# Token-major dilated values, a three-pass output projection and single-pass root spreads in a two-block transformer kernel

### What does this kernel compute?

```python
# block 1: window attention and gated delta net, joined by one output projection
mix = jnp.concatenate([attn_o, dn_o], axis=-1) @ w_out[l]      # 512x1024 @ 1024x1024
x = x + _rms_norm(mix, g_mix_post[l])
...
# block 2, layer 0: three dilated attentions (g) over 16 heads of 64
qkv = (u @ w_qkv).reshape(b, s, N_DIL, 3, N_HEADS, HEAD_DIM)
for g in range(N_DIL):
    q = rope(rms_norm(qkv[:, :, g, 0], q_gain[g]))
    k = rope(rms_norm(qkv[:, :, g, 1], k_gain[g]))
    o, lse = dilated_attention(q, k, qkv[:, :, g, 2], DIL_WINDOWS[g], DIL_RATES[g])
...
# block 2, layer 1: queries of the sparse attention, normalised per head of 64
q = rms_norm(qg[..., :hdim].reshape(b, s, N_HEADS, HEAD_DIM), q_gain)
```

### What does the change do?

The weights of the first output projection are laid out by tile and go through the split in three passes; half of its input is split in the stage before, and sums that stood around its products move between them. The dilated values are projected with tokens over partitions: four blocks of 128 tokens, each 384 columns wide (three groups), straight into the layout that the attention reads; the transposes go, the queries and keys of all groups come first, and the second group's square sums move from point 18 to point 16. The sparse queries' roots are split in two parts on VectorE, turned by four transposes, copied by ScalarE and spread by four matmuls of 512 columns; the first spread moves behind the eighth query tile.

```diff
-        "w_in": w_in, "w_out": slabs_of(x["w_out"][0]), "w_ckv": slabs_of(x["w_ckv"][0]),
+        "w_in": w_in, "w_out": slabs_by_tile(x["w_out"][0]), "w_ckv": slabs_of(x["w_ckv"][0]),
...
@@ pe_dilated
-            def turn_values(g):
-                pe.wait_ge(v_ready, e.nth(v_ready))
-                t = e.give(tp, e.tp)
-                for b in range(NB):
-                    mm = pe.transpose(turn_bank[t][:, b * P:(b + 1) * P], d_vt[g % 2][:, b * P:(b + 1) * P], ident)
-                mm.then_inc(tp.full[t], 1)
...
-                    if m in (8, 18, 26):
+                    if m in (8, 16, 26):
                         sums()
-                    if m in (22, 23):
-                        turn_values(m - 22)
...
-            for t in range(9):
+            for t in range(6):
...
+            e.slab.next()
+            ps = []
+            for b in range(NB):
+                s = e.give(e.S, e.sc)
+                out, tokens = e.S.bank[s][:, 0:3 * P], slice(b * P, (b + 1) * P)
+                for kt in range(KT):
+                    if b == 0 and kt % 2 == 0:
+                        ps.append(e.take(part, e.part))
+                    p, w = ps[kt // 2], slice(kt % 2 * 3 * P, (kt % 2 + 1) * 3 * P)
+                    mm = pe.matmul(out, x_hi[:, kt, tokens], w_hi[p][:, w], start=kt == 0, stop=False)
...
+                    pe.matmul(out, x_lo[:, kt, tokens], w_hi[p][:, w], start=False, stop=False)
+                    mm = pe.matmul(out, x_hi[:, kt, tokens], w_lo[p][:, w], start=False, stop=kt == KT - 1)
+                    if b == NB - 1 and kt in (1, 3, 5):
+                        mm.then_inc(part.free[p], 1)
+                    if kt == KT - 1:
+                        mm.then_inc(e.S.full[s], 1)
+                    if b == 0 and kt % 2 == 1:
+                        between(18 + kt // 2)
+            e.owed = ps[-1]
+            between(26)
@@ act_dilated
+            def value_blocks():
...
+                    for b in range(NB):
+                        s = e.take(e.S, e.sc)
+                        x = act.activation(d_v[:, :, b, :], e.S.bank[s][:, 0:3 * P].rearrange("p (g d) -> p g d", g=3),
+                                           ACT.Copy)
+                        if b == NB - 1:
+                            x.then_inc(v_ready, 1)
+                        act.drain().then_inc(e.S.free[s], 1)
...
+            value_blocks()
             if not project:
                 return
-            values_turned(0)
             act_table(e, ACT.Sqrt)
-            swap_in(2, 1)
-            values_turned(1)
             w_hi_part(12)
             w_hi_part(13)
-            value_tile(2)
             act.wait_ge(cols_kept, e.nth(cols_kept))
             act.activation(root, root, ACT.Sqrt, scale=1.0 / HALF, bias=small[:, 120:121]).then_inc(rooted, 1)
+            act.drain()
             act_table(e, ACT.Exp)
             w_hi_part(14)
@@ pe_run, first output projection
-            pe_slab(e, range(4), KT, 512, lambda k: y[:, k, :])
...
-            pe_slab(e, range(4), KT, 512, lambda k: y[:, k, :], between={1: spread_mem})
+            pe_parts(e, PARTS, KT, x_hi, x_lo, x_lo_ready, between={3: sum_mem})
+            pe_parts(e, PARTS, KT, x_hi, x_lo, between={1: spread_mem})
+            pe_settle(e)
@@ pe_run, sparse queries
-            pe.wait_ge(inverted, e.nth(inverted))
+            pe_turn_roots(e, e.A, e.acc)
+            pe_tile_parts(e)
             for j in range(4):
-                pe_spread(e, NB, 2, j)
-            pe_tile_parts(e)
+                pe_spread_rows(e, e.A, e.acc, rows_sparse, j)
...
@@ act_delta
-            act_square(e, y[:, 4:8, :], 4)
+            act.activation(f_t[:, 0:4, :], y[:, 4:8, :], ACT.Square).then_inc(squared, 1)
+            act_w_hi(e, 0, D)
+            for k in range(4):
+                act.activation(x_hi[:, k, :], y[:, k, :], ACT.Copy).then_inc(x_hi_ready, 1)
             act_root(e, 16, 1.0 / P)
...
@@ dve_run, first output projection
+                if k >= 2:
+                    dve_sum_square(e, k - 1)
+                if k == 4:
+                    mem_norm()
+                if k in (2, 3, 5, 6):
+                    dve_ada(e, 2)
+
+            dve_linear_parts(e, y, 1, out_tile, first=4, ahead=0)
```

More of the change, by code:

```diff
@@ L210, in weight_stream @@
     w_in = np.concatenate([slabs_by_tile(w_in[:, :20 * P]), ends[None]], 0)
-    qkv = x["a_w_qkv_2"][0].reshape(D, 3, 3, PAIRS, P).transpose(0, 3, 1, 2, 4).reshape(D, -1)
+    qkv = x["a_w_qkv_2"][0].reshape(D, 3, 3, PAIRS, P).transpose(0, 3, 1, 2, 4)
+    qk = slabs_of(qkv[:, :, :, 0:2].reshape(D, -1), P).reshape(PAIRS, 2, 3, P, D).transpose(0, 1, 3, 2, 4)
+    v = slabs_of(qkv[:, :, :, 2].reshape(D, -1), 3 * P).reshape(PAIRS, 1, P, 3 * D)
+    qkv = np.concatenate([qk.reshape(PAIRS, 2, P, 3 * D), v], 1).reshape(-1, P, 3 * D)
     w_kv = x["w_kv_2"].reshape(D, 3, 2, P)
@@ L221, in weight_stream @@
     parts = {
-        "w_in": w_in, "w_out": slabs_of(x["w_out"][0]), "w_ckv": slabs_of(x["w_ckv"][0]),
+        "w_in": w_in, "w_out": slabs_by_tile(x["w_out"][0]), "w_ckv": slabs_of(x["w_ckv"][0]),
         "w_cq": slabs_by_tile(x["w_cq"][0]), "w_co": slabs_by_tile(x["w_co"][0]),
-        "qkv": slabs_of(qkv, P).reshape(-1, 3, P, D).transpose(0, 2, 1, 3).reshape(-1, P, 3 * D), "a_w_o": slabs_by_tile(x["a_w_o_2"][0]),
+        "qkv": qkv, "a_w_o": slabs_by_tile(x["a_w_o_2"][0]),
         "w_kv": w_kv, "w_v": values, "phi": phi1, "phi2": phi2[None],
@@ L849, in pe_product, with pe_parts @@
             return pe.matmul(out, w_lo[p][:, w], hi, start=False, stop=last)
-        def pe_parts(e, tiles, nkt, hi, lo, ready=None, late=None, by_tile=False):
+        def pe_parts(e, tiles, nkt, hi, lo, ready=None, late=None, by_tile=False, between={}):
             pe = e.eng
@@ L873, in pe_parts @@
                     e.owed = p
+                if t in between:
+                    between[t]()
         def pe_parts_opening(e, hi, lo):
@@ L1074, in act_copy, with act_linear_parts @@
             e.eng.activation(dst, bank[s][:, 0:width], ACT.Copy, scale=scale).then_inc(e.A.free[s], 1)
-        def act_linear_parts(e, src, made, tile, table=None, first=0):
+        def act_linear_parts(e, src, made, tile, table=None, first=0, ahead=PARTS - 1):
             act = e.eng
@@ L1088, in act_linear_parts @@
                 tile(k)
-                if k < KT - 1:
+                if k < PARTS + ahead:
                     act_w_hi(e, k % PARTS, D)
@@ L1208, in act_ffn, with dve_invert @@
                 e.acc.pos += KT
-        def dve_invert(e, cols, factor=1.0, some=None):
+        def dve_invert(e, cols, factor=1.0, some=None, parts=None):
             dve = e.eng
@@ L1218, in dve_invert @@
                 r = dve.tensor_scalar(inv[:, 0:some], inv[:, 0:some], factor, None, ALU.mult)
-            r.then_inc(inverted, 1)
+            if parts is None:
+                r.then_inc(inverted, 1)
+            else:
+                e.link(r, dve_step)
+                parts(inv[:, 0:cols])
         def dve_add_normed(e, src, gain, after=None):
@@ L1236, in dve_add_normed, with dve_linear_parts @@
             e.seat(fresh).pos += KT
-        def dve_linear_parts(e, src, made, tile, first=0):
+        def dve_linear_parts(e, src, made, tile, first=0, ahead=PARTS - 1):
             dve = e.eng
@@ L1509, in two_blocks @@
         ada_bufs = [[cut(keep, 2048, D), cut(tables, 2688, D), cut(work, 11848, D)],
-                    [*(cut(keep, D * i, D) for i in range(3)), cut(work, 13696, D), cut(tables, 2688, D)],
+                    [*(cut(keep, D * i, D) for i in range(3)), cut(work, 14336, D), cut(tables, 2688, D)],
                     [cut(keep, D * i, D) for i in range(3)]]
@@ L1738, in pe_delta @@
             pe_stay_busy(e, 10)
-            pe_cols(e, sq, 4, NB, False, 1, 6)
+            pe_cols(e, f_t, 4, NB, False, 1, 6)
             for j in range(4):
@@ L1897, in dve_delta @@
             e.stage_end("delta")
+            dve_w_lo(e, 0, D)
+            for k in range(4):
+                dve.wait_ge(x_hi_ready, e.nth(x_hi_ready))
+                tt(x_lo[:, k, :], y[:, k, :], x_hi[:, k, :].bitcast(F32), ALU.subtract).then_inc(x_lo_ready, 1)
             dve_invert(e, 16)
@@ L1926, in window_units @@
             return units
[L1928 to L1931, removed]
+        x_q = cut(work, 4096, KT, S)
+        x_buffers = [cut(work, 10240 + MEM * i, MEM) for i in range(3)], [cut(work, 11008 + MEM * i, MEM) for i in range(2)]
+        x_k = cut(work, 8192, KT, MEM)
+        x_v = cut(work, 12288, 2, D)
         mem_in = cut(work, 8192, KT, MEM)
         mem_n = cut(work, 10240, KT, MEM)
-        mem_sq = sq[:, 0:4, :].rearrange("p a (b c) -> p (a b) c", b=2)
+        mem_sq = cut(work, 12288, KT, MEM)
         def cross_units():
@@ L1951, in two_blocks @@
         d_qk = [[[cut(work, 8192 + 1024 * par + S * x, S) for x in range(2)],
```

(106 more changed lines are left out.)

### Where does the old version spend its time?

The page is one execution under the profiler, slowest core; times in us unless marked ns, Lnnn a source line. Parts: engine busy times, 40 slices in busy tenths (PEclk is TensorE's granted clock), DMA queues, the critical chain, the costliest instruction groups (busy, mean ns, idle before and its releaser), DMA issues.

```text
span 3817.0 us, 49898 instructions
## 1 busy us (share of the span) xinstructions
PE 3641.2 (95%) x19260; PEld 2943.6 (77%) x19260; DVE 1911.6 (50%) x3886; ACT 1423.2 (37%) x2522; POOL 107.3 (3%) x183
## 2 busy tenths in 40 slices
PE   7989999999999999999999989999899998889999
PEld 6779956788887888777777768888788886678887
DVE  6756735555455545455555544333433345764332
ACT  3251212432233222455656543223332234863222
POOL 0000000010001000000000000000000000000000
PEclk9989999999998999999999989999899999999999
DMA  6200025235543554211111112222223221012222
GB/s 242 94 1 1 1 104 222 94 117 181 179 173 117 180 191 147 71 68 62 50 51 51 71 54 91 88 108 89 90 83 108 80 75 45 2 45 83 88 94 77
DMA packets 47157, 359.74 MB, mean 94 GB/s; under 512 B 5216, under 2 KB 5600, under 8 KB 28128
## 3 DMA queue, kind: packets, MB, share of 16 engines
q1 hardware_dynamic: 23472, 269.31, 19.3%
q0 software_dynamic: 23472, 87.50, 6.8%
HBM read 354.69 MB, written 2.10 MB: 93 GB/s over the span
## 4 chain that ended last, share of the span: by engine, by line
PE 84%; DVE 8%; issue 3%; ACT 3%; DVEq 1%; DMA 0%; PEld 0%; ACTq 0%; PEldq 0%; POOL 0%; SPq 0%; POOLq 0%
PE bank L843 22%; PE bank L849 21%; PE bank L848 21%; PE bank L1677 5%; PE bank L805 2%; PE bank L2003 1%; PE bank L982 1%; PE bank L2020 1%; PE bank L1991 1%; PE bank L2476 1%; PE bank L2443 1%; PE bank L1979 1%; DVE w_lo_sb L1278 1%; PE bank L823 1%; PE bank L2465 1%
## 5 line engine op out<-in xcount | busy, mean ns | idle before, releaser
L843 PE MATMUL bank<-x_hi_sb,w_hi_sb 128*128 128x512 f32 x2872 | 1147.2, 399 | 49.8 <-DVE w_lo_sb L1278 15.2
L849 PE MATMUL bank<-x_hi_sb,w_lo_sb 128*128 128x512 f32 x2872 | 1124.9, 392 | 0.0
L848 PE MATMUL bank<-x_lo_sb,w_hi_sb 128*128 128x512 f32 x2872 | 1124.6, 392 | 0.0
L843 PEld LDWEIGHTS bank<-x_hi_sb,w_hi_sb 128*128 128x128 f32 x2872 | 542.2, 189 | 197.9 <-issue 62.1
L1101 ACT ACTIVATE w_hi_sb<-slab_sb 128x1024 fp32r<-128x1024 f32 (+2 forms) x547 | 498.8, 936 | 508.6 <-PE bank L843 321.1
L1278 DVE TENSOR_TENSOR w_lo_sb<-slab_sb,w_hi_sb 128x1024 fp32r<-128x1024 f32 (+2 forms) x547 | 571.2, 1076 | 182.5 <-ACT w_hi_sb L1101 167.2
L849 PEld LDWEIGHTS bank<-x_hi_sb,w_lo_sb 128*128 128x128 f32 x2872 | 542.2, 189 | 117.0
L848 PEld LDWEIGHTS bank<-x_lo_sb,w_hi_sb 128*128 128x128 f32 x2872 | 542.9, 189 | 106.6
L1444 DVE TENSOR_TENSOR hid_sb<-silu_gate_sb,bank 128x512 f32<-128x512 f32 x110 | 75.6, 687 | 602.4 <-PE bank L849 602.4
L843 PE MATMUL bank<-hid_hi_sb,w_hi_sb 128*128 128x512 f32 x880 | 342.8, 390 | 0.0
L849 PE MATMUL bank<-hid_hi_sb,w_lo_sb 128*128 128x512 f32 x880 | 342.6, 389 | 0.0
(11 more groups left out here) (360 smaller groups left out, 3837.7 us busy)
## 6 DMA issues: line engine op xcount, KB each, us to landing
slab_sb<-weights SPq DMA_DIRECT2D x79, 2048.0 KB, 7.9
keep_sb<-ada POOLq DMA_DIRECT2D x133, 512.0 KB, 4.5
slab_sb<-weights SPq DMA_DIRECT2D x44, 1536.0 KB, 6.5
slab_sb<-weights SPq DMA_DIRECT2D x20, 1280.0 KB, 6.0
tables_sb<-ada POOLq DMA_DIRECT2D x14, 512.0 KB, 6.6
work_sb<-ada POOLq DMA_DIRECT2D x13, 512.0 KB, 7.6
h_sb<-x SPq DMA_DIRECT2D x4, 512.0 KB, 6.4
out<-h_sb SPq DMA_DIRECT2D x8, 256.0 KB, 2.0
```

Source lines behind the costliest of these rows:

```text
L843: mm = pe.matmul(out, w_hi[p][:, w], hi, start=first, stop=False)
L848: pe.matmul(out, w_hi[p][:, w], lo, start=False, stop=False)
L849: return pe.matmul(out, w_lo[p][:, w], hi, start=False, stop=last)
```

### How long did it take before?

| what | value |
| --- | --- |
| median of 3 runs | 3819.65 us (3818.27 to 3820.21) |
| profiled execution, its time / its span | 3818.83 us / 3817.0 us |
| TensorE busy | 3641.2 us, 95% of the span |
| VectorE busy | 1911.6 us, 50% |
| ScalarE busy | 1423.2 us, 37% |
| mean granted TensorE clock | 0.977 |
| chain that ended last, by engine | PE 84%, DVE 8%, issue 3%, ACT 3% |

### Faster or slower?

Change in run time: +0.52%.

The changed kernel takes 3838.45 us (median of 6 runs, 3831.56 to 3844.86); the kernel before takes 3818.84 us (6 runs, 3817.64 to 3820.21). The ratio is 1.0052, with a 95% interval of 1.0042 to 1.0062: slower by about 20 us, where 3806 us was forecast.

The account below looks back on a forecast made before the run. TensorE, busy for 95% of the span, was taken as the bound. From 3819.65 us, 11 for the output projection and 3 for the roots came off and 1 for the dilated values was added: about 3806 us, range 3793 to 3816.

Parts of the forecast that it names:

- The boundary wait: Between pairs in the dilated stage: next weight parts come about 4 us late, square sums cover 1.7, leaving about 2.2 us.
- the price of that wait: Dilated stage: the new wait of about 2.2 us at 7 boundaries was counted as a loss of 15 us.
- the transposes' 14 us: Dilated values: three sets of four transposes per pair go, up to 0.66 us a set; 1.7 us over 8 pairs, 14 us.
- The first output projection: Its two slabs, 55.4 us as plain fp32, take some 43.5 us in three passes; gain about 11 us.
- the second half of the input: First output projection: 1 us left for splitting the half of the input not split in the stage before.
- The sparse queries' roots: First spread of 3.71 us becomes four transposes and four products, about 1.3 us; second gains less; 3 us counted.
- The strongest way to slower: Pair boundaries: wait of 5 us rather than 2.2, roots' chain running late, adds 20 us; time 3826 us.

### Why was the prediction wrong?

**The main cause.** The kernel is slower because, at each of the seven boundaries between two pairs of heads, TensorE waits 2.2 us for the next pair's first weight parts and then runs at half its clock: the granted clock falls to 0.50 within the wait or at its end and stays there for between 3 and 7 us. The four token blocks that now compute a pair's values hold all four weight parts until the last block, and ScalarE starts the next two only behind that block's copy and a table load of 1.28 us. With the two high parts made ahead of that copy, and nothing else altered, the kernel took 3812.99 us instead of 3838.45 us. That is 25 us, more than the whole loss of 20 us.

**The boundary wait: seen, and sized right.** The prediction derived this wait from the order of ScalarE's work and gave it 2.2 us at 7 boundaries, 15 us. The trace has 15.6 us in 7 waits.

**One step that failed: the price of that wait.** The prediction put the boundary at the 15 us of the wait itself and left out what TensorE does afterwards. The granted clock was 1.00 up to the wait and 0.50 behind it, so the next pair's first products started 0.43 us apart and not 0.23. Nine matmuls without use in the wait, with the parts as late as ever, kept the clock at 1.00 and took the kernel from 3838.45 to 3826.85 us: the clock is worth about 12 us, nearly as much as the wait. The Trainium skill, page "TensorE: Matmul & The Clock Gate", section "HAM oscillation — how this bites in real kernels", describes a kernel in which a wait between groups of matmuls sends the engine back to its low clock, so that each group starts slow. The waits of its example are longer than the 2.2 us here; the trace agrees on what follows them, with 0.50 at all seven boundaries.

**The larger step that failed: the transposes' 14 us.** The prediction expected the twelve transposes of a pair to come back as 14 us, which would make the dilated part even. They did not. With the boundary repaired as above, the dilated stage took 709.0 us in the profile, 3.2 us more than the 705.8 us of before, so this step alone is off by some 17 us, where the boundary's price is off by some 13 (the repair took 28.4 us off the stage in the profiles, against 15).

The transposes were worth less to begin with. The prediction took the duration of a set, 0.66 us, where the next product starts 0.42 us after the set does (1717.04 to 1717.46 us). That is some 10 us over 24 sets, and not 14.

The new order takes this back. The first token block takes the four weight parts of its slab one after another, two tiles of the input each, and waits for them: 12.5 us in 16 waits over the stage, where all waits for parts had come to 6.6 us before. The narrower products lose some 2.6 us over eight pairs: 0.1735 us from start to start for 384 columns against 0.227 us for 512, so 96 of them take 16.66 us and 72 of the others 16.34 us. And in the first pair, which has no attention to run in between, two of the waits (2.6 and 1.7 us) are followed by a clock of 0.50 for more than 5 us. With the boundary repaired, the opening of the stage with the first pair took 95.0 us against 90.1 before, and the six pairs behind it 501.9 against 504.2 us together. So the first pair alone costs more than what the stage is behind, and a later pair gains about 0.4 us where 1.7 us was forecast. How much each of these causes is worth was worked out from the traces; no run took one of them away.

**The first output projection: some 8 us instead of 11.** The stage behind this projection starts 7.9 us earlier in the profile, at 565.36 us instead of 573.21; the stretch from the projection's first product to that point went from 62.0 to 55.7 us, and the rest was gained ahead of it. The prediction left 1 us for the second half of the input, but ScalarE first waits for the memory's load and squares it, and TensorE waits for the tiles behind that: 6.1 us in the changed kernel, 4.4 us with the dilated part put back. On the kernel with the dilated part put back (3806.52 us), moving the squares behind the split gave 3799.16 us, 7.4 us less, and a stretch of 50.4 us, 11.6 us shorter than before. The products were sized well; the order of ScalarE's work in that stage was not read. Together with the sparse queries' roots the projection gains 11 us over the whole kernel (3806.52 against 3817.55 us), where 14 us was forecast.

**The sparse queries' roots: over-estimated.** From the first square sums of the queries to the first product of the attention the profile has 49.9 us before and 48.9 us after, about 1 us instead of 3. The first spread fell from 3.71 us to about 2.1 us (four transposes and four products), where 1.3 us was estimated. The second brought next to nothing: before, TensorE waited 1.94 us for the roots there, and now it waits 1.43 us for their parts and 0.68 us for the copied rows, and the four swaps behind it took 5.08 us instead of 3.70.

**The range.** It ended at 3816 us. The clock alone does not account for the miss: with the clock kept up in the waits the kernel still took 3826.85 us. The strongest way to slower, named with 3826 us, was at the right place but by another mechanism: a wait of 5 us because the roots' chain runs late, where the wait stayed at 2.2 us and the clock fell. Any slowing beyond 0.2% was given a chance of only 6%.

### What carries over to other kernels?

When a loop's order changes, ask for each buffer when its last reader is done, and what stands ahead of the next writer on its engine: blocks over tokens read every weight part until the last block, so four parts that used to be refilled during the work are refilled at its end, unless the refill is put ahead of other work there. A wait in the middle of a dense stream of matmuls is to be priced with the time behind it too: here 2.2 us cost about 1.7 us more (12 us over seven). The worth of small matmuls that go is read from the starts and not from their durations, and little of it is left when the new order asks for its inputs faster than the engines that prepare them can follow.

### What did the runs show of the hardware?

The length of an idle stretch alone did not tell whether the clock fell. A wait of 2.2 us behind the square sums was followed by a clock of 0.50 in the changed kernel, seven times of seven. The turn of the loop over the pairs, passed twice, can leave TensorE idle too. In the run with the parts made ahead the clock fell at the first turn, behind an idle stretch of 1.54 us, and stayed at 1.00 at the second, behind 1.52 us. The first of them:

```profile
1787.00:1789.90 2.90, 1.36 (x13) 1.28 (x13) 0.94 (x5) 2.72 (x5) 0.00 (x0) 1.00 0.02 6
1789.90:1793.30 3.40, 3.40 (x8) 2.70 (x9) 1.08 (x2) 2.15 (x4) 0.00 (x0) 0.52 0.03 7
```

In the kernel before, the clock stayed at 1.00 behind 2.00 us of idle time at the first turn; at the second, behind 1.66 us, it fell within 1 us of the first product, which itself had its usual length of 0.49 us. In the run with the wait filled, an idle stretch of 1.56 us at the first turn left the clock at 1.00 over the 4.6 us behind it. In every case the engine had been running at 1.00 until then. What tells these apart stays open.
